# The order of each engine's work within a step of a pipelined gated recurrence

**Profile.** The page is one execution under the profiler, slowest core; times in us unless marked ns, Lnnn a source line. Parts: engine busy times, 40 slices in busy tenths (PEclk is TensorE's granted clock), DMA queues, the critical chain, the costliest instruction groups (busy, mean ns, idle before and its releaser), DMA issues.

```text
span 2581.5 us, 35743 instructions; the slowest of 8 cores (2565.0 to 2581.5 us)
## 1 busy us (share of the span) xinstructions
PE 2171.2 (84%) x12400; PEld 1017.9 (39%) x12400; DVE 1198.7 (46%) x1592; ACT 766.6 (30%) x1123; POOL 843.9 (33%) x849
## 2 busy tenths in 40 slices
PE   1575666788999899999987666688799989999998
PEld 0233432333444344444434343233344434444443
DVE  1447864676335422312264687557733452232226
ACT  1555543322222311011145554332222241101111
POOL 2446541276443300000143564116744330000012
PEclk9787878999999999999998887899999999999999
DMA  9216252213112243122261624232311312211213
GB/s 212 62 43 124 54 107 52 39 33 98 33 34 82 42 74 70 25 41 43 60 156 20 140 46 87 68 54 39 98 29 25 95 20 47 49 30 33 45 34 131
DMA packets 63840, 166.09 MB, mean 64 GB/s; under 512 B 31280, under 2 KB 40240, under 8 KB 53936
## 3 DMA queue, kind: packets, MB, share of 16 engines
q0 software_dynamic: 18544, 95.82, 21.2%
q1 hardware_dynamic: 45120, 67.98, 8.9%
HBM read 230.24 MB, written 29.36 MB: 101 GB/s over the span
## 4 chain that ended last, share of the span: by engine, by line
PE 67%; DVE 14%; issue 8%; DMA 4%; ACT 4%; POOL 3%; SPq 1%; DVEq 1%; ACTq 0%; POOLq 0%
PE ps L783 44%; PE ps L1166 12%; PE ps L1124 4%; PE ps L1106 3%; DMA wp<-wt 2%; DVE wk L1743 2%; PE ps L680 1%; PE ps L978 1%; DVE PT L1662 1%; DVE ntmp L762 1%; PE ps L862 1%; DMA tncm<-tb 1%; SPq L2124 1%; DVE wg L1496 1%; DVE em L1646 1%
## 5 line engine op out<-in xcount | busy, mean ns | idle before, releaser
L783 PE MATMUL ps<-h,wp 128*128 128x512 bf16 x6272 | 1477.9, 391 | 177.0 <-DVE qt L1674 42.6
L783 PEld LDWEIGHTS ps<-h,wp 128*128 128x128 bf16 x6272 | 618.1, 100 | 963.2 <-issue 292.8
L1894 DVE TENSOR_TENSOR act<-ps,sil 128x512 bf16<-128x512 f32 x176 | 121.4, 692 | 482.6 <-PE ps L783 473.3
L602 POOL DMA_DIRECT2D wp<-wt x120 | 66.2, 552 | 837.1 <-PE ps L783 621.2
L1166 PE MATMUL ps<-act,wp 128*128 128x512 bf16 x1408 | 305.5, 379 | 4.1 <-DVE act L1894 4.1
L1428 ACT ACTIVATE sil<-ps 128x512 f32<-128x512 f32 x176 | 104.6, 597 | 643.1 <-PE ps L783 643.1
L1416 ACT ACTIVATE sg<-ps 128x512 f32<-128x512 f32 x256 | 152.9, 597 | 439.0 <-PE ps L783 310.4
L1832 DVE SCALAR_TENSOR_TENSOR x<-ps,mod,x 128x512 f32<-128x512 f32 x192 | 144.2, 751 | 241.8 <-PE ps L1166 194.4
L1166 PEld LDWEIGHTS ps<-act,wp 128*128 128x128 bf16 x1408 | 137.5, 98 | 171.1 <-issue 5.9
L1812 POOL TENSOR_TENSOR mt<-mt,pr 128x512 f32<-128x512 f32 x96 | 138.0, 1438 | 161.9 <-DVE pr L1787 161.1
L1787 DVE TENSOR_TENSOR pr<-ps,sg 128x512 f32<-128x512 f32 x128 | 88.3, 690 | 142.4 <-ACT sg L1416 76.1
(11 more groups left out here) (146 smaller groups left out, 2162.8 us busy)
## 6 DMA issues: line engine op xcount, KB each, us to landing
wp<-wt POOLq DMA_DIRECT2D x52, 1024.0 KB, 9.2
wp<-wt POOLq DMA_DIRECT2D x48, 512.0 KB, 5.1
x<-xT SPq DMA_DIRECT2D x8, 2048.0 KB, 17.9
wp<-wt POOLq DMA_DIRECT2D x16, 704.0 KB, 6.5
xs<-x SPq DMA_DIRECT2D x4, 2048.0 KB, 6.9
x<-xs SPq DMA_DIRECT2D x4, 2048.0 KB, 12.6
yT<-yb SPq DMA_DIRECT2D x32, 256.0 KB, 2.7
ub<-stg SPq DMA_DIRECT2D x4, 1536.0 KB, 5.2
```

Of the source, the lines that this page charges most:

```text
L783: i = K.pe.e.matmul(K.ps[bank][:], lhsT=wt[:, off + kc * step:off + kc * step + 128], rhs=K.h[:, kc, GS[g]], start=(kc == 0), stop=(kc == ...
L1894: dve.e.tensor_tensor(out=K.ffa[:, jj, GS[g]], in0=K.ps[2 * (u % 2) + 1][:], in1=K.sil[u % 2][:], op=ALU.mult).then_inc(*S["fact"].up((l, ...
```

**Timings so far.**

| what | value |
|---|---|
| time, median of 3 runs | 2586.33 us (2584.76 to 2586.72) |
| time of the profiled execution | 2582.51 us |
| its span, slowest core (of 2565.0 to 2581.5) | 2581.5 us |
| mean granted clock of TensorE, that core | 0.941 |
| TensorE busy | 2171.2 us, 84% |
| VectorE busy | 1198.7 us, 46% |
| ScalarE busy | 766.6 us, 30% |
| GpSimd busy | 843.9 us, 33% |
| first and last work on the recurrence's keys | 61.1 and 1671.0 us |
| zeroing of the keys for the second layer's recurrence | 1342.8 us |

**Computes.**

```python
def hgrn_chunk_scan(q, logf, v, s0):
    ...
    qc, lf, vc = chunks(q), chunks(logf), chunks(v)
    kc = -jnp.expm1(lf)
    bcum = jnp.cumsum(lf, axis=3)
    blast = bcum[..., -1:, :]
    ...
    decay = jnp.exp(jnp.where(mask[:, :, None], diff, -jnp.inf))
    scores = jnp.einsum("bhntk,bhntsk,bhnsk->bhnts", qc, decay, kc)
    o_intra = jnp.einsum("bhnts,bhnsv->bhntv", scores, vc)
    chunk_kv = jnp.einsum("bhnsk,bhnsv->bhnkv", kc * jnp.exp(blast - bcum), vc)
    chunk_decay = jnp.exp(blast[..., 0, :])
    ...
    o_inter = jnp.einsum("bhntk,nbhkv->bhntv", qc * jnp.exp(bcum), s_starts)
    o = (o_intra + o_inter).transpose(0, 2, 3, 1, 4).reshape(B, L, H, v.shape[-1])
    return o, s_final
```

**Modification.** The order of the calls in the four step functions is changed. No instruction is added or removed, no tile or buffer changes, and the waits before each instruction stay; they go with it to its new place. On TensorE the forget projection goes ahead of the transposes, the first fill goes between the transposes and the state products, and the normalising sum goes behind the scores. On ScalarE the two exponentials are the first thing of a step, the logarithm comes right behind the first fill, and the second fill goes behind the copy of the keys. On VectorE the key products come first, then states, output sum and the key factor, and only then the first fill; the scan goes ahead of stage d and of the second fill. On GpSimd tables and keys come first, then the states' copy, then all fills.

```diff
--- before.py
+++ after.py
@@ -1035,19 +1035,19 @@
 
 def pe_step(K, l, s):
     f, a, b, c, d = stages(s)
-    if b is not None:
-        pe_TR(K, l, b)
     if f is not None:
         pe_F(K, l, f)
     if b is not None:
+        pe_TR(K, l, b)
+    pe_fill(K, l, s, 0)
+    if b is not None:
         pe_KV(K, l, b)
-    pe_fill(K, l, s, 0)
-    if d is not None and second(d):
-        pe_OS(K, l, d)
     if c is not None:
         pe_out(K, l, c)
     if b is not None:
         pe_SC(K, l, b)
+    if d is not None and second(d):
+        pe_OS(K, l, d)
     if a is not None:
         pe_Q(K, l, a)
     pe_fill(K, l, s, 1)
@@ -1297,6 +1297,19 @@
     f, a, b, c, d = stages(s)
     if s < 2:
         x_free(K, act, l, s + 2)
+    if a is not None:
+        act.wait_ge(S["scan"], (l, a))
+        if a >= 2:
+            act.wait_ge(S["kh"], (l, a - 2))
+            act.wait_ge(S["qp"], (l, a - 2))
+            act.wait_ge(S["e1t"], (l, a - 2))
+        act.e.activation(out=K.e1[a % 2][:], in_=K.sg_t[a % 2][:], func=AF.Exp).then_inc(*S["e1"].up((l, a)))
+        act.wait_ge(S["scan"], (l, a))
+        if a >= 2:
+            act.wait_ge(S["kh"], (l, a - 2))
+            act.wait_ge(S["kp"], (l, a - 2))
+            act.wait_ge(S["kn"], (l, a - 2))
+        act.e.activation(out=K.em_t[a % 2][:], in_=K.sg_t[a % 2][:], func=AF.Exp, scale=-1.0).then_inc(*S["em"].up((l, a)))
     if b is not None:
         act.wait_ge(S["tr"], (l, b))
         if b >= 2:
@@ -1314,19 +1327,13 @@
             act.wait_ge(S["em"], (l, f - 2))
         act.e.activation(out=K.sg_t[f % 2][:], in_=K.ps[K.bank[("F", l, f)]][:], func=AF.Sigmoid).then_inc(*S["sig"].up((l, f)))
     act_fill(K, l, s, 0)
-    if a is not None:
-        act.wait_ge(S["scan"], (l, a))
-        if a >= 2:
-            act.wait_ge(S["kh"], (l, a - 2))
-            act.wait_ge(S["qp"], (l, a - 2))
-            act.wait_ge(S["e1t"], (l, a - 2))
-        act.e.activation(out=K.e1[a % 2][:], in_=K.sg_t[a % 2][:], func=AF.Exp).then_inc(*S["e1"].up((l, a)))
-        act.wait_ge(S["scan"], (l, a))
-        if a >= 2:
-            act.wait_ge(S["kh"], (l, a - 2))
-            act.wait_ge(S["kp"], (l, a - 2))
-            act.wait_ge(S["kn"], (l, a - 2))
-        act.e.activation(out=K.em_t[a % 2][:], in_=K.sg_t[a % 2][:], func=AF.Exp, scale=-1.0).then_inc(*S["em"].up((l, a)))
+    if f is not None:
+        p, dr, g = JOBS[f]
+        act.wait_ge(S["sig"], (l, f))
+        if f:
+            act.wait_ge(S["scan"], (l, f - 1))
+        act.e.activation(out=K.lf_t[:], in_=K.sg_t[f % 2][:], func=AF.Ln, scale=K.omlt[:, l, dr * 2 + p:dr * 2 + p + 1],
+                         bias=K.lbt[:, l, dr * 2 + p:dr * 2 + p + 1]).then_inc(*S["lnf"].up((l, f)))
     if d is not None and second(d):
         act.wait_ge(S["osum"], (l, d))
         if d != 4:
@@ -1339,14 +1346,6 @@
         if c >= 8:
             act.wait_ge(S["of"], (l, [i for i in range(4, 8) if JOBS[i][2] == JOBS[c][2]][0]))
         act.e.activation(out=K.o_acc[:, GS[JOBS[c][2]]], in_=K.ps[6][:], func=AF.Copy).then_inc(*S["oacc"].up((l, c)))
-    if f is not None:
-        p, dr, g = JOBS[f]
-        act.wait_ge(S["sig"], (l, f))
-        if f:
-            act.wait_ge(S["scan"], (l, f - 1))
-        act.e.activation(out=K.lf_t[:], in_=K.sg_t[f % 2][:], func=AF.Ln, scale=K.omlt[:, l, dr * 2 + p:dr * 2 + p + 1],
-                         bias=K.lbt[:, l, dr * 2 + p:dr * 2 + p + 1]).then_inc(*S["lnf"].up((l, f)))
-    act_fill(K, l, s, 1)
     if a is not None:
         act.wait_ge(S["kp32"], (l, a))
         act.wait_ge(S["zero"], l)
@@ -1354,6 +1353,7 @@
             act.wait_ge(S["score"], (l, a - 2, 1))
             act.wait_ge(S["score"], (l, a - 2, 0))
         act.e.activation(out=key_blocks(K.keys[a % 2], JOBS[a][1], -1), in_=source_blocks(K.em_t[a % 2], 0, 0), func=AF.Copy).then_inc(*S["kp"].up((l, a)))
+    act_fill(K, l, s, 1)
     if c is not None and second(c):
         act.wait_ge(S["pg"], (l, c))
         if c not in (4, 5):
@@ -1588,8 +1588,6 @@
 
 
 def dve_fill(K, l, s, i):
-    for mb in mod_place(l, s, i):
-        dve_mod(K, *mb, K.bank[("mod",) + mb])
     S, n = K.S, a_slot(s, i)
     if 0 < n <= 8:
         dve_a_lo(K, l, n - 1)
@@ -1623,21 +1621,6 @@
     f, a, b, c, d = stages(s)
     if s < 2:
         x_free(K, dve, l, s + 2)
-    dve_fill(K, l, s, 0)
-    if f is not None:
-        p, dr, g = JOBS[f]
-        dve.wait_ge(S["sig"], (l, f))
-        if f >= 2:
-            dve.wait_ge(S["kp32"], (l, f - 2))
-        dve.e.tensor_scalar(out=K.k_t[f % 2][:], in0=K.sg_t[f % 2][:], scalar1=K.omn[:, l, dr * 2 + p:dr * 2 + p + 1],
-                            scalar2=K.omlt[:, l, dr * 2 + p:dr * 2 + p + 1], op0=ALU.mult, op1=ALU.add).then_inc(*S["k"].up((l, f)))
-    if c is not None and second(c):
-        sl = GS[JOBS[c][2]]
-        dve.wait_ge(S["out"], (l, c))
-        dve.wait_ge(S["oacc"], (l, first_job(c)))
-        dve.e.tensor_tensor(out=K.o_acc[:, sl], in0=K.o_acc[:, sl], in1=K.ps[6][:], op=ALU.add).then_inc(*S["oadd"].up((l, c)))
-    if b is not None:
-        dve_states(K, l, b)
     if a is not None:
         dr = JOBS[a][1]
         endc = 31 if dr == 0 else 0
@@ -1653,6 +1636,23 @@
             dve.wait_ge(S["score"], (l, a - 2, 1))
         dve.e.tensor_tensor(out=key_blocks(K.keys[a % 2], dr, 0), in0=source_blocks(K.em_t[a % 2], dr, 0),
                             in1=apx(K.e1[a % 2][:, endc:endc + 1], [[128, 4], [32, 4], [0, 32]]), op=ALU.mult).then_inc(*S["kh"].up((l, a)))
+    for mb in mod_place(l, s, 0):
+        dve_mod(K, *mb, K.bank[("mod",) + mb])
+    if b is not None:
+        dve_states(K, l, b)
+    if c is not None and second(c):
+        sl = GS[JOBS[c][2]]
+        dve.wait_ge(S["out"], (l, c))
+        dve.wait_ge(S["oacc"], (l, first_job(c)))
+        dve.e.tensor_tensor(out=K.o_acc[:, sl], in0=K.o_acc[:, sl], in1=K.ps[6][:], op=ALU.add).then_inc(*S["oadd"].up((l, c)))
+    if f is not None:
+        p, dr, g = JOBS[f]
+        dve.wait_ge(S["sig"], (l, f))
+        if f >= 2:
+            dve.wait_ge(S["kp32"], (l, f - 2))
+        dve.e.tensor_scalar(out=K.k_t[f % 2][:], in0=K.sg_t[f % 2][:], scalar1=K.omn[:, l, dr * 2 + p:dr * 2 + p + 1],
+                            scalar2=K.omlt[:, l, dr * 2 + p:dr * 2 + p + 1], op0=ALU.mult, op1=ALU.add).then_inc(*S["k"].up((l, f)))
+    dve_fill(K, l, s, 0)
     if b is not None:
         tri = apx(mp(K, "triF" if JOBS[b][1] == 0 else "triB"), [[0, 4], [1, 128]])
         for hh in range(2):
@@ -1672,6 +1672,12 @@
         if a >= 2:
             dve.wait_ge(S["out"], (l, a - 2))
         dve.e.tensor_tensor(out=K.qt[a % 2][:], in0=q[:], in1=K.e1t[:], op=ALU.mult).then_inc(*S["qt"].up((l, a)))
+    if f is not None:
+        dr = JOBS[f][1]
+        dve.wait_ge(S["lnf"], (l, f))
+        dve.wait_ge(S["k"], (l, f))
+        dve.e.tensor_tensor_scan(out=by_dir(dr, K.sg_t[f % 2][:]), data0=mp(K, "rmask"), data1=by_dir(dr, K.lf_t[:]), initial=0.0, op0=ALU.mult, op1=ALU.add).then_inc(
+            *S["scan"].up((l, f)))
     if d is not None and second(d):
         sl = GS[JOBS[d][2]]
         dve.wait_ge(S["orec"], (l, d))
@@ -1681,12 +1687,6 @@
         dve.e.scalar_tensor_tensor(out=K.ob_out[:, JOBS[d][0], sl], in0=K.r_t[:], scalar=cp(K, f"hng{l}", JOBS[d][0], 1), in1=K.sgl[d % 2][:], op0=ALU.mult, op1=ALU.mult).then_inc(
             *S["ob"].up((l, d)))
     dve_fill(K, l, s, 1)
-    if f is not None:
-        dr = JOBS[f][1]
-        dve.wait_ge(S["lnf"], (l, f))
-        dve.wait_ge(S["k"], (l, f))
-        dve.e.tensor_tensor_scan(out=by_dir(dr, K.sg_t[f % 2][:]), data0=mp(K, "rmask"), data1=by_dir(dr, K.lf_t[:]), initial=0.0, op0=ALU.mult, op1=ALU.add).then_inc(
-            *S["scan"].up((l, f)))
     dve_fill(K, l, s, 2)
 
 
@@ -2002,14 +2002,12 @@
     if s == 1:
         for o in (0, 191):
             gp.e.memset(apx(K.stg[:, 0, 0, 0, o:o + 1], [[192, 64]]), 0.0).then_inc(*S["apad"].up(l))
-    pool_fill(K, l, s, 0)
     if a is not None:
         pool_tables(K, l, a)
+        pool_keys(K, l, a)
     if b is not None:
         pool_states(K, l, b)
-    if a is not None:
-        pool_keys(K, l, a)
-    for i in (1, 2):
+    for i in range(3):
         pool_fill(K, l, s, i)
     if s == (C_AT - 1) // 3:
         pool_cpad(K, l)
```

**After the run.** New time over old: 1.0082, so slower.

The changed kernel took 2606.91 us (median), the kernel before 2585.57 us in the same comparison: a ratio of 1.0082, with a 95% interval of 1.0068 to 1.0097. It is slower by 0.8%, some 21 us. In each comparison some runs had one die slower than the other; the ratios leave those out and so do the times given for the last experiment, while the other times are medians of all runs.

The account below looks back on a forecast made before the run. A chain through in-order queues, with no engine full, was taken to bound each recurrence step; 1.5 us off each of 40 steps made 60 us, 2.3%, so 2526 us, with a range of 2478 to 2582.

Parts of the forecast that it names:

- the prediction's sum: Both recurrences: 1.5 us off each of 40 steps, 60 us in all, with no arithmetic added.
- The first claim: Both recurrences: in-order queues bound a step of about 17 us; exponentials and key products start right after the scan.
- One of the waits named: Projections on TensorE wait for qt, which stands behind the key products on VectorE: 21 us in one recurrence.
- The second: ScalarE: one more table load of 1.28 us in perhaps 10 steps a layer, mostly in its idle time.
- The third: VectorE's loop from scan through key products, states and qt back to scan: 13 us plus its fill, against 17 a step.
- The strongest way to the other side: VectorE's queue: head wait about 2.5 us, later fill; 1 us net in each of 40 steps, 2626 us; chance of slower 0.13.
- the step from which the prediction had its durations: One step with the table load ahead of the exponentials beginning at 1502.0 and the key product at 1506.4.

Follow-up runs that it names:

- the last experiment: The changed kernel with VectorE's first fill, TensorE's state products and GpSimd's first fill all put back: 2525.21 and 2523.29 us, against 2584.03 us before.

**Why the prediction was wrong.**

The prediction was 2526 us, 60 us faster; the kernel became 21 us slower. In short: a gain of that size is there when three calls stay where they were, and moving those three, which the prediction's sum counted as free, cost more than that gain. The main cause is that VectorE's first fill can no longer run beside TensorE's.

*The first claim was that a step is bound by a chain through queues worked off in order, not by an engine, and that exponentials and key products freed from it give about 1.5 us a step, 60 us in all.* The gain is there, though not in the kernel that was predicted. With VectorE's fill, TensorE's state products and GpSimd's fill put back where they had been, and all the rest as the change has it (exponentials, key products, tables and keys first, scan and logarithm earlier, the forget projection ahead of the transposes, the normalising sum behind the scores), the kernel took 2523 and 2525 us in two runs, against 2584 before: 60 us. GpSimd's wait for the exponentials, 215.7 us over the kernel before, was 96.4 us in the changed kernel and 52.8 us in this one, and from one query product to the next it took 19.2 us in the first layer and 17.2 us in the second, for 21.0 and 18.9 before. How the 60 us divide among the parts that stayed was not measured, and that they equal the figure predicted is partly luck. One of the waits named did not fall in the changed kernel: that of the projections for qt in the second recurrence (21.3 us before, 23.0 as changed).

*The second was that nothing but some 10 table loads a layer is added, mostly in ScalarE's idle time.* The count was near: 24 loads of 1.28 us came in the two layers, and ScalarE was busy 32 us longer. The kernel with VectorE's fill alone put back (2543 us) and the one with all three put back (2524 us) have them all, so they are not what made the change slower; how much they cost within these times was not measured.

*The third was the sum: VectorE's new loop is "13 us plus its fill", against 17 a step.* Here it failed. It added up what VectorE does and took the place of the fill in the queue as indifferent. (Its two figures are weak as well: the 13 us were given without rows and no run measured them, and the 17 us, 335 us over 20 steps, are less than the 21.0 and 18.9 us that it took from one query product to the next.) The change put VectorE's first fill behind states and output sum, and at the same time TensorE's first fill ahead of the state products and the outputs, which states and output sum wait for. So VectorE can't begin its fill before TensorE has ended its own, though the two are made to run side by side, and the banks and convolution weights that VectorE's fill hands over come late for TensorE. This is the main cause. With VectorE's fill alone put back ahead of the states the kernel took 2543.0 us, 64 us less than as changed and 1.4% faster than before (ratio 0.9855, 0.9814 to 0.9895). The reverse shows the same: the kernel before, with only the fills, state products and normalising sum moved so, took 2624.2 us, 1.6% slower (ratio 1.0164, 1.0139 to 1.0188). In the trace VectorE sat idle for 73.6 us before its states, waiting for the state products, in 19 waits of up to 6.9 us; before the change in none. The waits are spread over nine or ten steps of each layer, but only few steps grew much, those where both engines have a large fill: one of 21.2 us became 28.0, as TensorE waited 5.65 us for a bank, and from the last query product to the last output it took 81 us in each layer, in place of 69 and 70.

*The strongest way to the other side was named as a head wait of 2.5 us in VectorE's queue together with a later fill, 1 us net in each of 40 steps, 2626 us.* Half of it was the cause: the later fill. The head wait was there too (VectorE stood 38.7 us for the exponentials' second tile over the kernel, for 7.1 before) and stayed, with 34.1 and 31.1 us, in the two kernels that were faster than before. What was missed is that the fill is late because TensorE's own fill now stands ahead of what VectorE waits for, and that the price doesn't come evenly in 40 steps by a microsecond, but mainly in the few in which both engines have a large fill; that can be read from a timeline of such a step, and the step from which the prediction had its durations is one of them, but only its lines for the exponentials had been used.

*Not considered at all: the place of GpSimd's fill.* Halo, store and load of the convolution's table are a chain of their own, whose length hardly changed (from the store's issue to the load's 5.4 us before and 5.7 us as changed, and 5.9 us more until the data was used). With the halo behind tables and keys the store was issued 3.5 us later than before while the rest was 4 us ahead, and ScalarE waited 28.0 us for it in two steps. With GpSimd's fill alone put back the wait was 5.6 us and the kernel took 2592.6 us, 14 us less than as changed.

On core 1 the span grew by 16.9 us; TensorE was busy 9.5 us less (2161.7 for 2171.2) and idle 26.4 us more, at a mean granted clock of 0.939 for 0.941. The loss is thus waiting, not a slower clock, over the whole kernel. Within the slow step both show. The granted clock was 0.98 in the stretch from 1498 to 1501 us; TensorE waited 2.54 us for a bank, to 1501.8, and from 1501 to 1514.2 us the granted clock was 0.50, the level of 1.2 GHz. So it was low already ahead of the 5.65 us of waiting, and the projection behind them, 8 matmuls, took 3.57 us; from 1516 to 1520 us the clock was 1.00, the level of 2.4 GHz. With VectorE's fill put back the wait of 2.54 us was there too, the long one was not, the clock was 1.00 in every stretch from 1464 to 1474 us, and the projection took 1.89 us. That kernel's span on core 1 is 59.6 us shorter than as changed; 14.8 us of that is less busy time of TensorE (2146.9 us, at a mean granted clock of 0.950), the rest is less waiting.

**What to carry to other kernels.**

Where several engines work off filler work beside a chain, each engine's filler has to stand ahead of the instruction that waits for what the other engine does behind *its* filler; otherwise the two fillers run one after the other. So before moving an instruction that waits up in an in-order queue, or filler down, write beside each wait what the other engine must have passed by then, and do it for the steps with the largest filler, not for a typical one. And when a chain is made faster, look for the transfers whose start it sets: one that just came in time before will be waited for, and more so if its start was moved back.

**What the runs showed of the hardware.**

VectorE's key products and gated outputs, which read two SBUF tiles, took 28 to 41% less time in the median of the changed kernel, for the same sizes. The second key product's duration (ns, least, median, most) in the changed kernel:

```profile
L1637 DVE TENSOR_TENSOR keys<-em,e x32: 692/712/1711, 84.5 to 1633.0; 128x512 bf16<-128x512 f32 x32
```

Before, the median was 1210 ns, and that of the gated output 1225 ns against 752. They are long where GpSimd works on large SBUF tiles at the time. In the trace before, the eight gated outputs with nothing of GpSimd beside them took 0.75 us, and the eight beside its weight products took 1.70 us. The second key product took 1.21 us in all 14 cases in which it began beside GpSimd's copy of the states (`Sb`), and ended 0.55 us after that copy. Beside GpSimd's table operations of 12 columns or fewer it took 0.69 to 0.72 us, and so it did in the two cases (286.03 and 1525.07 us) in which it began 0.09 us ahead of GpSimd's keys. That the order alone lowers VectorE's busy time by 13 us (1198.7 to 1185.8, core 1) had not been foreseen. The Trainium skill, "SBUF — State Buffer", section "SBUF: two separate sides", says that a VectorE operation with two SBUF inputs and a GpSimd operation that reads SBUF share one port pair, which the first to start holds for its whole instruction. The trace agrees with that rule as to which of the two is delayed: VectorE's product was long where GpSimd had begun a large operation first, and short where it began first itself. No run here isolates it.

A table load cost ScalarE its own 1.28 us and no more that can be seen: a load at 1499.81 was followed by the sigmoid at 1501.10, and one at 1501.77 by the logarithm at 1503.07, 1.29 and 1.30 us later. The Trainium skill, "ScalarE: Activation LUTs", section "What ACT_TABLE_LOAD costs", puts a switch at about 2.66 us, a load of 1283 ns and a drain of 1380 ns. The load's length agrees; the drain doesn't show in these back-to-back lines, and here the measurement decides.
